# Last chunk of a down projection: the fourth product accumulated on the seventh's banks, and the last norm of rows 4 to 7 by halves

### What is the reference?

```python
# first block (w_down: 2816 x 1024; 22 tiles of 128 rows)
x = x + (silu(h @ w_gate) * (h @ w_up)) @ w_down
x = rms_norm(x, final_norm)
# second block (w_ff2: 4096 x 1024; 32 tiles of 128 rows)
f = square(relu(h @ w_ff1)) @ w_ff2
return x + rms_norm_2(f, g_post_ffn)
```

### What does the change do?

In the last chunk of both down projections P4 goes on accumulating on the four banks of P7 (`start` is not set), once VectorE has emptied them. P7's result goes to quarter 22 by VectorE directly; P4's bank then holds P7 + P4, and goes to quarter 21. GpSimd adds `DV` (now P1 + P6) to quarters 22 and 21 right behind P6, ahead of the norms of rows 0 to 3 (for 21 in layer 1: behind them). P7's last two steps run bank by bank. VectorE adds P7's banks 0 and 1 at i = 6, and banks 2 and 3 after the loop. In layer 2 the last norm of rows 4 to 7 is done by halves: squares, sums and gain of the second halves come ahead of P4's banks.

```diff
@@ -87,6 +87,14 @@
         self.next = b + 1
         self.held[b] = hold
         assert self.place.get(key, (b, self.uses[b])) == (b, self.uses[b]), key
+        self.place[key] = b, self.uses[b]
+        self.order.setdefault(key, len(self.order))
+        self.uses[b] += 1
+        return b
+
+    def again(self, key, before):
+        b = self.place[before][0]
+        assert self.held[b] and self.place.get(key, (b, self.uses[b])) == (b, self.uses[b]), key
         self.place[key] = b, self.uses[b]
         self.order.setdefault(key, len(self.order))
         self.uses[b] += 1
...
@@ -617,7 +625,7 @@
         k = len(CHUNKS[lay]) - 1
         if tt < 4:
             return [bk.out(("pd", lay, k, "P3", tt))]
-        return [bk.out(("pd", lay, k, "P4", tt - 4)), c.at("d_v", (lay, k, "22", tt - 4))]
+        return [bk.out(("pd", lay, k, "P4", tt - 4)), bk.out(("pd", lay, k, "P7", tt - 4))]
 
     def parts(lay, m):
         return [(c0, wd) for mm, c0, wd in BLOCKS[lay] if mm == m]
...
@@ -921,23 +929,34 @@
 
                 def part(i, b):
                     key, op = d_key(lay, n, b), DOP[lay, n, i]
-                    if i == 0:
-                        open_bank(key)
+                    if i == 0 and n == last - 1:
+                        bk.again(key, d_key(lay, n - 1, b))
+                        w.wait_ge(*bk.empty(key))
+                    elif i == 0:
+                        open_bank(key, n == last - 2)
                     w.wait_ge(*c.at("d_al", (lay, n, i)))
                     w.wait_ge(*lo_done(op))
                     hh, hl = d_slot(lay, n, i, 0)[:, blk(b)], d_slot(lay, n, i, 1)[:, blk(b)]
                     wh, wl, dst = half_slot(WH, op), half_slot(WL, op), PS[:, bk.at(key), :]
-                    e.matmul(dst, hl, wh, start=(i == 0), stop=False)
-                    e.matmul(dst, hh, wl, start=False, stop=False)
-                    mm = e.matmul(dst, hh, wh, start=False, stop=(i == g - 1))
+                    e.matmul(dst, hl, wh, start=(i == 0 and n < last - 1), stop=False,
+                             skip_group_check=(n == last - 1))
+                    e.matmul(dst, hh, wl, start=False, stop=False, skip_group_check=(n == last - 1))
+                    mm = e.matmul(dst, hh, wh, start=False, stop=(i == g - 1), skip_group_check=(n == last - 1))
                     if i == g - 1:
                         mm.then_inc(*bk.fill(key))
                     elif b == 3 and n < last - 1:
                         mm.then_inc(*c.inc("d_mm", (lay, n, i)))
 
-                if n < last - 1:
+                if n < last - 2:
                     for i in range(g):
                         for b in range(4):
+                            part(i, b)
+                elif n == last - 2:
+                    for i in range(g - 2):
+                        for b in range(4):
+                            part(i, b)
+                    for b in range(4):
+                        for i in range(g - 2, g):
                             part(i, b)
                 else:
                     for bs in ((0, 1), (2,), (3,)):
...
@@ -947,6 +966,8 @@
                         if lay == 1 and bs[0] < 3:
                             back(3, bs[0])
                             back(3, bs[0] + 1)
+                    for b in range(4):
+                        bk.drop(d_key(lay, n, b))
                 for i in range(g):
                     used(DOP[lay, n, i], d_key(lay, n, 3))
             LAST[ops[DOP[lay, last - 1, g - 1]][2] + 1] = d_key(lay, last - 1, 3)
...
@@ -1594,16 +1615,17 @@
             tt = 4 * g + s
             if s >= 4:
                 return
-            if tt == 7:
-                w.wait_ge(*row_done(2, tt)[1])
-                w.wait_ge(*c.at("n_sq", (6, tt - 1)))
-                e.activation(SQ[:, hs(1)], X[:, tt, hs(1)], ACT.Square, accum_out=SS[2][:, tt:tt + 1]).then_inc(
-                    *c.inc("n_sq", (60, tt)))
+            if tt == 4:
+                for t in range(4, NT):
+                    w.wait_ge(*row_done(2, t)[1])
+                    w.wait_ge(*(c.at("n_sq", (60, t - 1)) if t > 4 else c.at("n_sq", (6, 3))))
+                    e.activation(SQ[:, hs(1)], X[:, t, hs(1)], ACT.Square, accum_out=SS[2][:, t:t + 1]).then_inc(
+                        *c.inc("n_sq", (60, t)))
             for done in row_done(2, tt):
                 w.wait_ge(*done)
             if tt >= 1:
                 w.wait_ge(*c.at("n_sq", (6, tt - 1)))
-            if tt < 7:
+            if tt < 4:
                 square(6, tt, SS[1][:, tt:tt + 1], SQ[:, :])
             else:
                 e.activation(SQ[:, hs(0)], X[:, tt, hs(0)], ACT.Square, accum_out=SS[1][:, tt:tt + 1]).then_inc(
...
@@ -2053,6 +2075,9 @@
                     w.wait_ge(*bk.out(("pd", lay, k, "P1", b)))
                     w.wait_ge(*place_written(k, b))
                     e.tensor_tensor(DV[:, b, :], ps, DV[:, b, :], ALU.add).then_inc(*bk.free(key))
+                elif p == "P7" and n == last - 2:
+                    w.wait_ge(*c.at("d_v", (lay, k, "22", b)))
+                    e.tensor_tensor(d_out("22", b), ps, d_out("22", b), ALU.add).then_inc(*bk.free(key))
                 elif p == "P7":
                     w.wait_ge(*bk.out(("pd", lay, k, "P6", b)))
                     w.wait_ge(*c.at("d_v", (lay, k, "12", b)))
...
@@ -2079,14 +2104,20 @@
                         d_sum(lay, n + 2, i)
                     if i < 4 and n and STEPS[lay][n - 1][1] != "P1":
                         add(n - 1, i)
+                    if n == last - 2 and i == 6:
+                        add(n, 0)
+                        add(n, 1)
                     if i < len(CHUNKS[lay][STEPS[lay][n + 1][0]]):
                         d_split(lay, n + 1, [i])
                     if n == last - 2:
                         fin(0, i)
                 if n == last - 2:
                     feed(d_key(lay, n - 1, 3))
-            for b in range(4):
+            for b in range(2, 4):
                 add(last - 2, b)
+            if lay == 2:
+                for tt in range(4, NT):
+                    second_half(tt)
             for b in range(4):
                 if lay == 1 and b % 2 == 0:
                     back(3, b)
...
@@ -2327,34 +2358,40 @@
 
         def finish(tt):
             w.wait_ge(*c.at("n_r", (6, tt)))
-            w.wait_ge(*(c.at("n_f", (6, tt)) if tt < 4 else c.at("n_g", tt)))
+            w.wait_ge(*c.at("n_f", (6, tt)))
             w.wait_ge(*c.at(f"xr{tt // 6}", (3, 0)))
             e.scalar_tensor_tensor(out=X[:, tt, :], in0=XG[:, tt % 2, :], scalar=RR[1][:, tt:tt + 1],
                                    in1=NX[tt // 6][:, tt % 6, :], op0=ALU.mult, op1=ALU.add).then_inc(*c.inc("n_out", tt))
 
-        def by_gain(tt, cs=slice(0, D), key=None):
-            done = row_done(2, tt)
-            for x in done if cs.stop - cs.start == D else [done[cs.start // 512]]:
-                w.wait_ge(*x)
+        def finish_halves(tt):
+            w.wait_ge(*c.at("n_r", (6, tt)))
+            w.wait_ge(*c.at("n_g", tt))
+            w.wait_ge(*c.at(f"xr{tt // 6}", (3, 0)))
+            for half, src in ((1, X[:, tt, :]), (0, XG[:, tt % 2, :])):
+                done = e.scalar_tensor_tensor(out=X[:, tt, hs(half)], in0=src[:, hs(half)], scalar=RR[1][:, tt:tt + 1],
+                                              in1=NX[tt // 6][:, tt % 6, hs(half)], op0=ALU.mult, op1=ALU.add)
+            done.then_inc(*c.inc("n_out", tt))
+
+        def second_half(tt):
+            w.wait_ge(*c.at("n_sq", (60, tt)))
+            e.tensor_scalar(VV[2][:, tt:tt + 1], SS[2][:, tt:tt + 1], 1.0 / D, EPS, ALU.mult, ALU.add).then_inc(
+                *c.inc("n_v", (60, tt)))
             w.wait_ge(*c.at("gb0", 5))
+            e.tensor_tensor(X[:, tt, hs(1)], X[:, tt, hs(1)], NG[:, 0, hs(1)], ALU.mult).then_inc(*c.inc("n_g", (tt, 1)))
+
+        def by_gain(tt):
+            w.wait_ge(*row_done(2, tt)[0])
             w.wait_ge(*c.at("n_out", tt - 2))
-            e.tensor_tensor(XG[:, tt % 2, cs], X[:, tt, cs], NG[:, 0, cs], ALU.mult).then_inc(
-                *c.inc("n_g", key or tt))
+            e.tensor_tensor(XG[:, tt % 2, hs(0)], X[:, tt, hs(0)], NG[:, 0, hs(0)], ALU.mult).then_inc(*c.inc("n_g", tt))
 
         def root_of(tt):
             variance(6, tt, SS[1], VV[1])
 
-        def last_half():
-            by_gain(7, hs(1), (7, 1))
-            w.wait_ge(*c.at("n_sq", (60, 7)))
-            e.tensor_scalar(VV[2][:, 7:8], SS[2][:, 7:8], 1.0 / D, EPS, ALU.mult, ALU.add).then_inc(
-                *c.inc("n_v", (60, 7)))
-
-        def last_root():
-            w.wait_ge(*c.at("n_sq", (6, 7)))
-            w.wait_ge(*c.at("n_v", (60, 7)))
-            e.scalar_tensor_tensor(out=VV[1][:, 7:8], in0=SS[1][:, 7:8], scalar=1.0 / D, in1=VV[2][:, 7:8],
-                                   op0=ALU.mult, op1=ALU.add).then_inc(*c.inc("n_v", (6, 7)))
+        def whole_root(tt):
+            w.wait_ge(*c.at("n_sq", (6, tt)))
```

(50 more changed lines are left out.)

### Where does the old version spend its time?

How to read it: one execution, slowest core, us unless ns; L and a number is a source line. 1 busy time by engine, 2 the same in 40 slices (tenths; PEclk the granted TensorE clock), 3 DMA queues, 4 the chain that set the end, 5 groups by cost and what they waited for, 6 DMA issues and landing times. The chain is left out here.

```text
span 2554.1 us, 34986 instructions
## 1 busy us (share of the span) xinstructions
PE 2522.4 (99%) x12846; PEld 2104.3 (82%) x12846; DVE 1548.2 (61%) x2565; ACT 1033.6 (40%) x2091; POOL 1208.6 (47%) x971
## 2 busy tenths in 40 slices
PE   8999999999999999999999999999999999999998
PEld 7888888777888888888888878899889888888886
DVE  6555444675536545454698752257556666587787
ACT  5332333584214332332444552157645233254443
POOL 4587766354525766666221762214556444200204
PEclk9999999999999999999999999999999999999999
DMA  6565665705551233332752345547443333364434
GB/s 219 202 239 206 230 224 190 278 18 201 187 181 74 98 126 124 115 109 106 280 194 98 111 144 171 168 96 167 140 130 110 110 114 116 143 221 155 166 107 157
DMA packets 171158, 397.55 MB, mean 156 GB/s; under 512 B 22818, under 2 KB 43938, under 8 KB 167330
## 3 DMA queue, kind: packets, MB, share of 16 engines
q1 hardware_dynamic: 170988, 395.32, 45.4%
HBM read 282.69 MB, written 112.31 MB: 155 GB/s over the span
## 5 line engine op out<-in xcount | busy, mean ns | idle before, releaser
L2398 POOL TENSOR_TENSOR WL<-WRAW,WH 128x512 fp32r<-128x512 f32 (+1 forms) x150 | 249.6, 1665 | 360.6 <-ACT WH L1103 360.3
L866 PE MATMUL PS<-HH,WL 128*128 128x512 f32 (+1 forms) x976 | 367.2, 376 | 1.0 <-DVE HS L1992 1.0
L869 PE MATMUL PS<-HH,WH 128*128 128x512 f32 (+1 forms) x976 | 366.1, 375 | 0.0
L868 PE MATMUL PS<-HL,WH 128*128 128x512 f32 (+1 forms) x976 | 366.1, 375 | 0.0
L1628 DVE TENSOR_TENSOR WL<-TS,WH 128x512 fp32r<-128x512 f32 x228 | 230.9, 1018 | 173.1 <-ACT WH L1103 173.0
L930 PE MATMUL PS<-WH,DAL 128*128 128x512 f32 x756 | 294.4, 389 | 0.0
L932 PE MATMUL PS<-WH,DAH 128*128 128x512 f32 x756 | 294.1, 389 | 0.0
L931 PE MATMUL PS<-WL,DAH 128*128 128x512 f32 x756 | 294.1, 389 | 0.0
L2590 POOL TENSOR_TENSOR X<-X,DV 128x512 f32<-128x512 f32 x56 | 90.1, 1632 | 353.0 <-DVE DV L2055 270.2
L866 PEld LDWEIGHTS PS<-HH,WL 128*128 128x128 f32 x976 | 183.7, 188 | 34.2 <-DVE HS L1992 1.3
L869 PEld LDWEIGHTS PS<-HH,WH 128*128 128x128 f32 x976 | 183.7, 188 | 33.2
(11 more groups left out here) (354 smaller groups left out, 5881.4 us busy)
## 6 DMA issues: line engine op xcount, KB each, us to landing
WRAW<-in_u_f SPq DMA_DIRECT2D x56, 512.0 KB, 3.7
WRAW<-in_u_in SPq DMA_DIRECT2D x54, 512.0 KB, 3.8
WRAW<-scr_t SPq DMA_DIRECT2D x52, 512.0 KB, 3.6
scr_h<-HS SPq DMA_DIRECT2D x96, 256.0 KB, 2.1
WRAW<-in_u_gu SPq DMA_DIRECT2D x44, 512.0 KB, 3.3
scr_t<-TTa SPq DMA_DIRECT2D x19, 1024.0 KB, 4.8
WRAW<-in_u_out SPq DMA_DIRECT2D x24, 512.0 KB, 3.5
scr_x<-X SPq DMA_DIRECT2D x24, 512.0 KB, 4.9
```

Source lines behind the costliest of these rows:

```text
L866: e.matmul(PS[:, b, 0:wd], wl[:, blk(kk)], op_moving(q, kk, c0, wd, 0), start=(kk == 0), stop=False)
L868: e.matmul(PS[:, b, 0:wd], wh[:, blk(kk)], op_moving(q, kk, c0, wd, 1), start=False, stop=False)
L869: mm = e.matmul(PS[:, b, 0:wd], wh[:, blk(kk)], op_moving(q, kk, c0, wd, 0), start=False, stop=(kk == 3))
L2398: e.tensor_tensor(lo, raw, hi.bitcast(F32), ALU.subtract).then_inc(*c.inc("w_lo_p", i))
```

### How long did it take before?

| | |
|---|---|
| time, median of 3 runs | 2557.12 us (2556.09 to 2557.84) |
| span of the profiled execution | 2554.1 us |
| TensorE (PE) busy | 2522.4 us, 99% |
| VectorE (DVE) busy | 1548.2 us, 61% |
| ScalarE (ACT) busy | 1033.6 us, 40% |
| GpSimd (POOL) busy | 1208.6 us, 47% |

### Faster or slower?

The kernel now needs 0.65% more time.

The changed kernel takes 2573.7 us (median of 4 runs, 2572.57 to 2574.8), against 2557.47 us for the kernel before (4 runs); the ratio is 1.0065, with a 95% interval of 1.0053 to 1.0078. It is 16.2 us slower. The span of its profiled execution is 2571.1 us, against 2554.1.

A forecast was written before the change was run, and what follows sets the result against it. TensorE was taken as the bound (99% busy). Terms: -5.0 - 0.7 + 4.8 + 7.2 = +6.3 us, plus 1.5 for the clock, so 2557.1 + 7.8 = 2564.9 us; range 2557.0 to 2571.0, 8 times in 10.

The forecast's parts named there:

- Slower, because P4's first bank waits for an addition that stands behind the norms of rows 0 to 3: Start of P4 in both layers: TensorE stalls until VectorE empties P7's bank at i = 6; chance of slower 0.71.
- The size of the stalls, 7.2 + 4.8 = 12.0 us: P4's start: bank free at 1440.3 in layer 1, a 7.2 us stall; at about 2525.1 in layer 2, 4.8 us.
- 1.5 us for the slower clock behind the pauses: After TensorE's pauses of 5 to 7 us: a slower stretch may follow, 1.5 us added in all.
- 5.0 us back in the tail: After TensorE's last matmul: VectorE should be waiting for the last bank instead of running behind, worth about 5.0 us.
- 0.7 us back in layer 1's transposes, and little caught up behind layer 1: Layer 1: the 0.7 us wait at 1439.90 may go; little of the stall comes back later, as everything hangs on TensorE.

### Why was the prediction right in direction and too small?

The main cause of the measured +16.2 us: VectorE empties the PSUM banks of P7, the last product but one of a down projection, too late, and P4, the last product, now waits for them. TensorE stood still for 9.8 us in layer 1 (the first block's down projection) and 8.3 us in layer 2 (the second's), and then ran at half clock, which cost another 2.8 and 2.3 us. With VectorE's additions of P7's first two banks moved from step i = 6 to i = 3 of its loop over P7, and nothing else changed, the kernel took 2555.9 us instead of 2573.7, within the noise of the kernel before (2557.25 us in the 17 runs beside it; ratio 0.9993, interval 0.9984 to 1.0002).

Step by step:

- **Slower, because P4's first bank waits for an addition that stands behind the norms of rows 0 to 3: right.** Both stalls are there, each released by that addition. With P4 on banks of its own neither start stalled, though the time was still 2565.3 us.
- **The size of the stalls, 7.2 + 4.8 = 12.0 us: this step failed; they measured 9.8 + 8.3 = 18.1 us.** VectorE's place at i = 6 was taken from the trace of the kernel before. But the change itself moved it: GpSimd's additions, once behind P7, now run ahead of the norms, next to VectorE's splits (the operations that make the low part of a 128x512 operand), and those then take 1.78 us instead of 0.68. VectorE's first addition of a P7 bank started 9.2 and 7.7 us behind P7's end instead of 6.5 and 4.1. With those GpSimd additions cut to one column it started 6.5 and 4.1 us behind again, the stalls were 7.1 and 4.7 us, nearly the forecast ones, and the time was 2566.4 us against the forecast 2564.9. The kernel before already had the price in its rows: a split beside a GpSimd addition took 1.78 us, as below, and splits that started beside a GpSimd multiplication of 2.4 us took 2.2 to 2.9 us.

```profile
1404.83 1.67 POOL L2590 TENSOR_TENSOR X<-X,DV 128x512 f32<-128x512 f32 x1 [35.34 <-DVE DV L2055]
1405.27 1.78 DVE L1935 TENSOR_TENSOR WL<-WRAW,WH 128x512 fp32r<-128x512 f32 x1
```

- **1.5 us for the slower clock behind the pauses: this term was too small by a factor of three.** In layer 1, 14 matmuls took 5.98 us (1443.22 to 1449.20) where 14 x 0.227 = 3.18 was due: 2.8 us. In layer 2, 11 took 4.80 us where 2.50 was due: 2.3 us. Together 5.1 us. With the last norm of rows 4 to 7 put back to whole rows the same two stalls cost 1.6 and 3.0 us more, so one trace gives this term only to about 1 us.
- **5.0 us back in the tail: right.** From the last matmul's start to the last finish it went from 9.08 to 4.14 us. It does not need the stall: with the bank additions at i = 3 it was 4.40 us. And hardly any of it came from the norm by halves in this kernel: with whole rows it was 4.31 us, though there VectorE had the stall's time to catch up. The rest came with P7's new way, in which GpSimd's eight additions no longer stand behind P7; its parts were not run apart.
- **0.7 us back in layer 1's transposes, and little caught up behind layer 1: right, the first a little small.** The wait below is gone, and the 16 transposes with it took 2.86 us before and take 1.66 now, 1.2 us less. Between the two layers only 0.5 us was made up.

```profile
1441.65 1.16 PE L724 MATMUL PS<-ID,HLF 128*128 128x128 f32 x8 [0.72 <-DVE DV L2059]
```

Put together with the measured terms, -4.9 - 1.2 + 9.8 + 8.3 + 5.1 = +17.1 us, against +17.0 between the two profiled executions. The forecast was +7.8: of the difference the stalls make 6.1 us and the clock 3.6, and the transposes take 0.5 back.

The slow splits agree with the Trainium skill, page "SBUF — State Buffer", section "Who interferes with whom": a VectorE instruction with two inputs in SBUF contends with a GpSimd instruction that reads SBUF, one with at most one such input does not (outside the two-port modes), and the shared ports are an exclusive lock. The trace agrees on both kinds: the splits (two SBUF inputs) went from 0.68 to 1.78 us, while the additions with one input in PSUM stayed at 0.68 us beside GpSimd in layer 1 (at 1419.23, within GpSimd's additions from 1413.68 to 1422.16).

What stays open: how much of the 8 us between the kernel before and the one with P4 on its own banks (2565.3 us) is VectorE's lateness, and how much is the second addition per bank that this experiment had to put in. And even with the early additions the 4.7 us won in the tail were lost again: 2.0 us on P7's bank 2 in layer 1 with a slow clock behind it, 1.2 us in layer 2, 0.8 of them a wait for a late split. A kernel that adds bank 2 early too was not run.

### What carries over to other kernels?

When a product goes on in the banks of the one before, the emptying engine's place in its own instruction stream becomes a wait of TensorE: compare the time when the bank is full with the time when that engine gets there, and put the emptying where both meet. Do not take that engine's schedule from the old trace if the change moves two-input work of GpSimd next to it; price each of its two-input operations at the slowed rate first. The stalls of 9.8 and 8.3 us cost 1.6 to 3.0 us each more than their length here, by the lower clock behind them.

### What did the hardware show that was not expected?

- Contention goes both ways and gives a steady beat: over 15.3 us GpSimd did nine additions at 1.70 us each and VectorE nine splits at about 1.70 us from start to start, where alone they take about 1.25 and 0.60. One after the other that would be 1.85 us for a pair, and a pair took 1.70.
- The clock also fell behind a short wait. With the early bank additions TensorE waited only 2.0 us in layer 1, behind 16 short transposes, and from 1446 us the granted clock was 0.50, though still 1.00 in the 2 us ahead of that. Behind the wait of 0.77 us in layer 2 of that kernel it stayed at 1.00. The stretches in layer 1 (length; PE busy; granted clock; DMA share; GB/s):

```profile
1442.00:1444.00 2.00, 1.43 (x14) 1.00 0.96 379
1444.00:1446.00 2.00, 0.58 (x3) 1.00 0.73 297
1446.00:1448.00 2.00, 2.00 (x6) 0.50 0.00 0
1448.00:1450.00 2.00, 2.00 (x7) 0.65 0.75 258
```

The Trainium skill, page "TensorE: Matmul & The Clock Gate", section "Part 1: The HAM clock gate (the "warmup" mystery)", tells of two clock states, 1.2 and 2.4 GHz, of which the lower is the idle one. The trace agrees on the two levels: matmuls of 512 columns came every 0.427 or every 0.227 us, but for the ones at a start or a change, and the granted clock was 0.50 or 1.00 in every stretch without a change in it.
